# Routed experts of a mixture-of-experts kernel: token rows as the stationary operand, gate and up weights split in two parts, one result row per token and rank

### Which function is being tuned?

```python
def _swiglu(t, wg, wu, wd):
    return (jax.nn.silu(t @ wg) * (t @ wu)) @ wd

def _moe(h, router_w, router_bias, exp_wg, exp_wu, exp_wd, sh_wg, sh_wu, sh_wd):
    ...
    gates = jnp.einsum('tk,tke->te', w, jax.nn.one_hot(eidx, N_EXPERTS)).astype(t.dtype)
    def add_expert(acc, xs):
        g_e, wg_e, wu_e, wd_e = xs
        return acc + g_e[:, None] * _swiglu(t, wg_e, wu_e, wd_e), None
    out, _ = lax.scan(add_expert, _swiglu(t, sh_wg, sh_wu, sh_wd),
                      (gates.T, exp_wg, exp_wu, exp_wd))

zl = _post_norm(zl, _mix_out(...), mod_l[2], ln1_g[l], ln1_b[l])
zl = _post_norm(zl, _moe(_modulate(zl, mod_l[3], mod_l[4]), *moe_p), mod_l[5], ln2_g[l], ln2_b[l])
```

### What does the change do?

The three weight arrays of the experts are laid out on the host as one array with 6144 values per partition and expert. ScalarE rounds all of them to float32r (high), VectorE subtracts (rest, written over the raw weights); there are two buffers for the high parts and four for raw and rest. In a block the turned token rows are the stationary operand, in two parts, and gate and up weights move, 256 columns at a time, in three terms. The hidden rows are then turned on TensorE, and the weight of the token is applied there. The modulation is applied to rows before they are stored to DRAM. Each token has four result rows in DRAM, one per rank; the scatter writes and no longer adds; gather and scatter have an index bound that leaves unused places out. The gate is applied at the end, where the four ranks of each tile and a base tile are loaded and summed. Long runs of removed lines are cut after their first; the functions above show them.

```diff
-        zn_dram = nc.dram_tensor("zn_rows", [SEQ + P, D], F32, kind="Internal").ap()
-        acc_dram = nc.dram_tensor("acc_rows", [SEQ + P, D], F32, kind="Internal").ap()
+        h2_dram = nc.dram_tensor("h2_rows", [SEQ, D], F32, kind="Internal").ap()
+        base_dram = nc.dram_tensor("base_rows", [SEQ, D], F32, kind="Internal").ap()
+        rank_dram = nc.dram_tensor("rank_rows", [TOPK * SEQ + P, D], F32, kind="Internal").ap()
...
+        raw_at = [OA, OC + 2048, OB, OB + EW]
+        slots_f32 = layer(F32, [(f"raw{n}", at, EW) for n, at in enumerate(raw_at)])
+        slots_f32r = layer(F32R, [(f"low{n}", at, EW) for n, at in enumerate(raw_at)]
+                           + [(f"high{n}", at, EW) for n, at in enumerate((OF, OD))]
+                           + [("row_parts", OA + 8192, 2 * D), ("hidden_parts", OD + 8192 + 512, 512)])
...
+            def expert(e, slot):
+                for n in range(3):
+                    piece = slice(2048 * n, 2048 * (n + 1))
+                    sp.dma_start(raw[slot][:, piece], exp_w[e][:, piece]).then_inc(weights_in[slot], 16)
 
             sp.wait_ge(proj_done, LT)
-            expert(0, 1)
-            expert(1, 2)
+            expert(0, 0)
+            expert(1, 1)
+            for t in range(LT):
+                sp.wait_ge(down_used, 2 * t + 2)
+                sp.dma_start(base_dram[t * P:(t + 1) * P, :], z1[:, t, :]).then_inc(acc_out, 16)
+            sp.wait_ge(acc_out, 16 * LT)
+            sp.wait_ge(ids_ready, 1)
+            expert(2, 2)
+            expert(3, 3)
...
+            sp.wait_ge(gathered, total * 16 + 32)
+            sp.wait_ge(x_lo_ready, total * 2 + 2)
+            sp.wait_ge(scattered, total * 16 + 32)
             for t in range(LT):
-                sp.dma_start(z1[:, t, :], acc_dram[t * P:(t + 1) * P, :]).then_inc(acc_in[t], 16)
+                for k in range(TOPK):
+                    a = k * SEQ + t * P
+                    sp.dma_start(ranks[t][:, k, :], rank_dram[a:a + P, :]).then_inc(ranks_in[t], 16)
...
-            def turn_rows(first=False):
+            def turn_rows():
                 for k in range(KD):
                     mm = nc.tensor.transpose(bank(2 + k // 4, P, (k % 4) * P), xe[:, k * P:(k + 1) * P], ident)
-                    if first and k == 0:
-                        mm.then_inc(edown, 1)
                 mm.then_inc(xT_done, 1)
 
+            def block(b, s):
+                ups = [v[:, 0:4096].rearrange("p (f k c) -> p f k c", f=2, k=KD) for v in (high[s % 2], low[s])]
+                downs = [v[:, 4096:EW].rearrange("p (k c) -> p k c", k=2) for v in (high[s % 2], low[s])]
+                pe.wait_ge(x_lo_ready, b * 2 + 2)
+                for f in range(2):
+                    for k in range(KD):
+                        for term, (a, w) in enumerate(((x_hi, ups[0]), (x_hi, ups[1]), (x_lo, ups[0]))):
+                            mm = nc.tensor.matmul(bank(f, 256), a[:, k, :], w[:, f, k, :], start=k == 0 and term == 0,
+                                                  stop=k == KD - 1 and term == 2)
+                    mm.then_inc(eup_done, 1)
+                pe.wait_ge(h_ready, b * 2 + 1)
+                nc.tensor.transpose(bank(6, P), hE[:, 0, :], ident).then_inc(hT_done, 1)
+                pe.wait_ge(gathered, b * 16 + 32)
+                turn_rows()
+                pe.wait_ge(h_ready, b * 2 + 2)
+                nc.tensor.transpose(bank(7, P), hE[:, 1, :], ident).then_inc(hT_done, 1)
+                pe.wait_ge(y_ready, b + 1)
+                for k in range(2):
+                    pe.wait_ge(h_lo_ready, b * 2 + k + 1)
+                    for h in range(2):
+                        for term, (a, w) in enumerate(((h_hi, downs[0]), (h_hi, downs[1]), (h_lo, downs[0]))):
+                            mm = nc.tensor.matmul(bank(4 + h), a[:, k, :], w[:, k, HALVES[h]],
+                                                  start=k == 0 and term == 0, stop=k == 1 and term == 2)
+                mm.then_inc(edown, 1)
+
+            def expert(e, s):
+                pe.wait_ge(low_ready, e * 3 + 1)
+                n, before = table(pe, e)
+                with pe.Fori(0, n) as j:
+                    block(before + j, s)
+
             pe.wait_ge(gathered, 16)
-            turn_rows(first=True)
+            turn_rows()
+            pe.wait_ge(first_low, 3)
             with pe.Fori(0, E // 4) as g:
                 for s in range(4):
-                    slot = (s + 1) % 4
...
+                    expert(4 * g + s, s)
...
+            def round_weights(s, pieces):
+                for n in pieces:
+                    piece = slice(2048 * n, 2048 * (n + 1))
+                    nc.scalar.copy(high[s % 2][:, piece], raw[s][:, piece]).then_inc(high_ready, 1)
+
+            def round_rows(n):
+                nc.scalar.copy(x_hi[:, 4 * n:4 * n + 4, :], bank(2 + n).rearrange("p (k t) -> p k t", k=4)).then_inc(x_hi_ready, 1)
+
+            def keep_down():
+                for h in range(2):
+                    ins = nc.scalar.copy(ye[:, HALVES[h]], bank(4 + h))
+                ins.then_inc(y_ready, 1)
+
+            act.wait_ge(logitsT_done, 2)
+            act.wait_ge(up_done, 4)
+            act.wait_ge(weights_in[0], 48)
+            round_weights(0, range(3))
+            act.wait_ge(down_done, 2 * LT)
+            act.wait_ge(weights_in[1], 48)
+            round_weights(1, range(3))
             act.wait_ge(ids_ready, 1)
             act.wait_ge(xT_done, 1)
-            keep_rows()
-            act.wait_ge(acc_out, 16 * LT)
-            with act.Fori(0, E // 4) as g:
+            round_rows(0)
+            round_rows(1)
+            act.wait_ge(down_used, 2 * LT)
+
+            def block(b, s):
+                for f in range(2):
+                    act.wait_ge(eup_done, b * 2 + f + 1)
+                    nc.scalar.activation(silE[:, f, :], bank(f, P), ACT.Silu).then_inc(esil, 1)
+                    if f == 0:
+                        act.wait_ge(scattered, b * 16 + 16)
+                        keep_down()
+                for f in range(2):
+                    act.wait_ge(hT_done, b * 2 + f + 1)
+                    nc.scalar.copy(h_hi[:, f, :], bank(6 + f, P)).then_inc(h_hi_ready, 1)
+                    act.wait_ge(xT_done, b + 2)
+                    round_rows(f)
+
+            def expert(e, s, uses):
+                n, before = table(act, e)
+                with act.Fori(0, n) as j:
+                    block(before + j, s)
+                if uses is None:
+                    return
+                after = act.value_load(nb_tab[0:1, bass.ds(E + e + 1, 1)], min_val=1, max_val=BLOCKS)
+                act.wait_ge(weights_in[(s + 2) % 4], uses * 48)
+                round_weights((s + 2) % 4, (0, 1))
+                act.wait_ge(edown, after)
+                round_weights((s + 2) % 4, (2,))
+
+            with act.Fori(0, E // 4 - 1) as g:
                 for s in range(4):
-                    slot = (s + 1) % 4
...
+                    expert(4 * g + s, s, g + 1 if s < 2 else g + 2)
+            for s in range(4):
+                expert(E - 4 + s, s, E // 4 if s < 2 else None)
+            total = act.value_load(nb_tab[0:1, 2 * E:2 * E + 1], min_val=1, max_val=BLOCKS)
+            act.wait_ge(edown, total)
+            act.wait_ge(scattered, total * 16 + 16)
+            keep_down()
...
-                                                ALU.subtract, ALU.mult).then_inc(zst_ready, 1)
+                        if i == 0:
+                            dve.wait_ge(mod_row_ready, 2)
+                        row = zst[:, i % 2, :]
+                        then(nc.vector.scalar_tensor_tensor(row, z, mv[:, i, 0:1], mod_row[:, 1, :], ALU.subtract, ALU.mult))
+                        nc.vector.scalar_tensor_tensor(row, row, rstd[:, i:i + 1], mod_row[:, 0, :],
+                                                       ALU.mult, ALU.add).then_inc(zst_ready, 1)
...
-            then(ts(ids[:, :], bank(7, NB), -1.0, cst[:, C_SPARE:C_SPARE + 1], ALU.mult, ALU.add))
-            V.tensor_copy(wts[:, 0:NB], bank(7, NB, NB)).then_inc(ids_ready, 1)
+            V.tensor_copy(ids[:, 0:1], cst[:, C_SPARE:C_SPARE + 1])
+            then(ts(ids[:, 1:], bank(7, NB), -1.0, cst[:, C_SPARE:C_SPARE + 1], ALU.mult, ALU.add))
+            V.tensor_copy(wts[:, 0:NB], bank(7, NB, NB))
+            then(ts(rows_of[:, :], ids[:, 1:], TOPK * SEQ, 1, ALU.bitwise_and, ALU.logical_shift_right))
+            then(ts(spare_of[:, :], ids[:, 1:], SEQ - 1, None, ALU.bitwise_and))
+            tt(rows_of[:, :], rows_of[:, :], spare_of[:, :], ALU.add).then_inc(ids_ready, 1)
             start_sums(1, 2)
 
-
...
+            def rest_of_weights(s, rounded):
+                for n in range(3):
+                    piece = slice(2048 * n, 2048 * (n + 1))
+                    dve.wait_ge(high_ready, rounded + n + 1)
+                    tt(low[s][:, piece], raw[s][:, piece], high[s % 2][:, piece].bitcast(F32), ALU.subtract)\
```

(125 more changed lines are left out.)

203 lines of the change are left out of this document (77 added, 126 removed).

### Where does the old version spend its time?

One profiled execution on the slowest core, in us unless ns is written; L12 is line 12 of the kernel. 1 busy time (PEld: TensorE's weight loads), 2 busy tenths in 40 slices (PEclk: granted clock), 3 DMA queues, 4 the chain that ended last, 5 costly groups with the idle time before them and its releaser, 6 DMA issues.

```text
span 1550.8 us, 24970 instructions
## 1 busy us (share of the span) xinstructions
PE 1423.3 (92%) x8773; PEld 1121.5 (72%) x8774; DVE 892.1 (58%) x1783; ACT 420.8 (27%) x844; POOL 364.3 (23%) x515
## 2 busy tenths in 40 slices
PE   4999998999999989999999899999999999999950
PEld 1654457878988878744434588899988989999950
DVE  5238648888788776344518655545454545454446
ACT  0221033334333335211210133313232232232212
POOL 1001036010000100034320033333332333333337
PEclk9999998999999999999999999999999999999985
DMA  9715410000000001340151799959699798885453
GB/s 320 285 55 169 157 45 1 1 1 1 1 1 1 1 1 48 118 181 28 41 203 55 258 295 337 339 112 303 168 345 287 221 291 241 259 251 108 95 138 160
DMA packets 132191, 229.64 MB, mean 148 GB/s; under 512 B 6269, under 2 KB 99830, under 8 KB 132086
## 3 DMA queue, kind: packets, MB, share of 16 engines
q1 hardware_dynamic: 116262, 170.67, 31.7%
q0 software_dynamic: 15872, 58.20, 15.9%
HBM read 187.96 MB, written 42.47 MB: 149 GB/s over the span
## 4 chain that ended last, share of the span: by engine, by line
PE 59%; DMA 21%; DVE 10%; issue 3%; POOL 2%; DVEq 1%; ACT 1%; SPq 1%; POOLq 0%; ACTq 0%
DMA acc_rows<-arena,id_out 19%; PE psum L633 9%; PE psum L1285 6%; PE psum L524 6%; PE psum L1134 5%; PE psum L644 4%; PE psum L548 4%; PE psum L1177 3%; PE psum L1122 3%; PE psum L1265 2%; PE psum L1267 2%; PE psum L1266 2%; DVE nmax L1642 2%; DVE arena L1523 2%; DVE arena L905 2%
## 5 line engine op out<-in xcount | busy, mean ns | idle before, releaser
L633 PEld LDWEIGHTS psum<-arena 128*128 128x128 f32 x2432 | 277.6, 193 | 13.5 <-issue 9.8
L633 PE MATMUL psum<-arena 128*128 128x128 f32 x2432 | 280.6, 276 | 5.7 <-issue 4.0
L905 DVE SCALAR_TENSOR_TENSOR arena<-psum,w_now,gates 128x512 f32<-128x512 f32 x108 | 76.1, 746 | 187.9 <-DMA acc_rows<-arena,id_out 168.3
L644 PE MATMUL psum<-parts 128*128 128x512 f32 x648 | 163.2, 401 | 15.0 <-DVE parts L898 14.9
L1285 PE MATMUL psum<-arena 128*128 128x64 f32 x1280 | 158.7, 272 | 0.0
L1285 PEld LDWEIGHTS psum<-arena 128*128 128x128 f32 x1280 | 154.9, 194 | 0.5 <-issue 0.5
L644 PEld LDWEIGHTS psum<-parts 128*128 128x128 f32 x648 | 118.3, 189 | 41.2 <-DVE parts L898 18.5
L1642 DVE TENSOR_REDUCE nmax<-psum 128x1 f32<-128x1280 f32 x64 | 95.3, 1488 | 52.6 <-PE psum L1267 52.4
L696 ACT ACTIVATE arena<-psum 128x128 f32<-128x128 f32 x108 | 29.9, 277 | 350.7 <-PE psum L633 350.7
L633 PEld LDWEIGHTS psum<-arena,arena_b 128*128 128x128 f32 x1024 | 116.2, 192 | 3.5 <-issue 2.9
L633 PE MATMUL psum<-arena,arena_b 128*128 128x128 f32 x1024 | 117.2, 275 | 1.0 <-issue 1.0
(11 more groups left out here) (255 smaller groups left out, 2126.0 us busy)
## 6 DMA issues: line engine op xcount, KB each, us to landing
arena<-in_exp_wg SPq DMA_DIRECT2D x24, 1024.0 KB, 8.1
arena<-in_exp_wu SPq DMA_DIRECT2D x24, 1024.0 KB, 12.0
arena<-in_exp_wd SPq DMA_DIRECT2D x24, 1024.0 KB, 15.4
arena<-in_ada_w SPq DMA_DIRECT2D x19, 1024.0 KB, 5.2
arena_b<-in_exp_wg SPq DMA_DIRECT2D x8, 1024.0 KB, 8.9
arena_b<-in_exp_wu SPq DMA_DIRECT2D x8, 1024.0 KB, 11.9
arena_b<-in_exp_wd SPq DMA_DIRECT2D x8, 1024.0 KB, 15.4
arena_b<-in_ada_w SPq DMA_DIRECT2D x5, 1024.0 KB, 12.3
```

Of the source, the lines that this page charges most:

```text
L633: mm = nc.tensor.matmul(bank(f, P, m * P), w[:, k, f * P:(f + 1) * P], xeT[:, k, :], start=k == 0, stop=k == KD - 1)
L644: mm = nc.tensor.matmul(bank(4 + h), a[:, k, :], w[:, k, HALVES[h]], start=k == 0 and term == 0, stop=k == 1 and term == 2)
L905: ins = stt(ye[:, HALVES[h]], bank(4 + h), w_now[:, 0:1], gates[:, 1, HALVES[h]], ALU.mult, ALU.mult)
```

### What were the times without the change?

| | |
|---|---|
| median of three runs | 1549.4 us (1549.0 to 1554.44) |
| span of the profiled execution | 1550.8 us |
| TensorE (PE) busy | 1423.3 us (92%) |
| VectorE (DVE) busy | 892.1 us (58%) |
| ScalarE (ACT) busy | 420.8 us (27%) |
| GpSimd (POOL) busy | 364.3 us (23%) |
| HBM read, written | 187.96 MB, 42.47 MB |

### Did it help?

Change in run time: +5.4%.

The changed kernel takes 1634.5 us (median of three runs, 1634.4 to 1635.9) against 1549.4 before: a ratio of 1.0545, 95% interval 1.0521 to 1.0569. It is slower by 85 us. The forecast was slower too, but by 39 us, and its range ended at 1618.

The account below looks back on a forecast made before the run. TensorE was taken to limit the expert loop, waiting on splits queued between experts. From 1549 us, 3 less for the loop, 38 more for the end and 4 more before the loop gave 1588 us, range 1555 to 1618.

Parts of the forecast that it names:

- The step that failed: the end: After the loop: four more VectorE passes over each of eight tiles, 1.2 to 1.5 us each, plus 38 us.
- The part before the loop: Before the expert loop: row copies of the modulation and the first splits add about 4 us.
- The loop: Expert loop: TensorE waits some 3 us on 30 experts followed by a split; 609 us against 612, hardly a gain.
- a block without a split after it: Expert loop: 24 blocks take 9.5 us each, with 5.5 for gate and up and 2.75 for down.
- one with it: Expert loop: 30 blocks followed by a split take about 12.7 us each, TensorE waiting some 3 us.
- The scatter and gather: Expert loop: scatter without addition and skipped places relieve DMA, but are no longer needed on the path; no size given.
- The direction: Whole kernel: slower, 1588 us against 1549, with chance 0.80.
- the rival: Expert loop: split hides, only 1 us per expert lost, loop 545 us, kernel about 1525 us; chance of faster 0.15.

### Why the prediction failed, and where it held

**The cause of the result.** The kernel is 82 us slower by the two profiled spans, and 70 of them arise after the last expert matmul: 124.3 us there against 54.4. There the four result rows of each token are now summed and gated, tile by tile, which an accumulating scatter did before. With these sums and the gate left out, on both engines, the stretch took 67.6 us: 57 us go with the arithmetic, and 13 stay for the loading of 16 MB more, which is hidden as long as the arithmetic is there. A tile took 4.1 us before and takes 12.4 now. The arithmetic costs so much because VectorE and GpSimd did not do it side by side. In the changed kernel GpSimd sums two of the four ranks (2.33 us a tile), and VectorE stood still 4.3 us a tile for it. With this pair sum moved one tile earlier in GpSimd's queue the waits were all but gone (2.3 us in all against 31.6), and a tile still took 11.66 us: two of VectorE's passes, of 1.22 us each, now took 2.71 and 3.25, for each met a GpSimd pass and ended 1.1 us after it. With the pair sum given to VectorE, the busier engine, a tile took 10.9 us and the end 12.5 us less.

**The step that failed: the end.** The prediction said that the end gets four more VectorE passes over each of eight tiles, by 1.2 to 1.5 us each, and hence 38 us in all. (By these figures 32 passes are 38 to 48 us; the 32 that it gives as the lower end is a slip.) The four passes were sized rightly, at 1.22 us. What failed is the tacit step that GpSimd's new pass and its old one run beside VectorE's, so that VectorE's own work would set the pace. That work is 8.2 us a tile, and the pace was 12.4, of which the order of the queues made 0.7 and the exclusion the rest. Eight times 4.2 us is 33 us, about the 32 that the prediction is short of at this place. A run free of the exclusion was not made, so the 8.2 is a sum of rows. The rows of the kernel before showed it, had they been read so: the final gain pass took 1492 ns on average in the end, where VectorE passes of that size took 1.22 us in the loop. In its timeline a GpSimd pass runs from 1523.04 to 1524.85, and the gain pass, begun at 1524.39, ends at 1525.93, again 1.1 us after GpSimd's.

The Trainium skill states this in "SBUF — State Buffer", section "Who interferes with whom": a VectorE instruction with two SBUF inputs contends with a GpSimd instruction that reads SBUF, the pair of ports is held for a whole instruction, and the other one blocks fully. The traces agree: beside a GpSimd pass of 2048 columns, one VectorE instruction took 4.92 us, and 0.71 without it.

**The part before the loop** was put at 4 us and took 29.6, a term too small by 26. Three things are in it.

First, the modulation is now applied to the rows themselves, by a second VectorE pass. It made a chain of VectorE and GpSimd the limit of a stage that TensorE had bound: 15.96 us a tile against 14.61, and without the pass 14.61 again, with the next stage 8.8 us sooner. Together with the matmuls that spread the modulation over the partitions, whose share is argued, this is 12.7 us.

Second, between there and the turning of the first rows 11.1 us were added, again by exclusion: three VectorE passes of the index lists took 14.1 us where they take 2.6. With the split of the first expert's weights moved from GpSimd to VectorE they fell back to that, the lists were ready 12.2 us sooner, and the loop began 6.9 us sooner.

Third, TensorE waits 7.6 us after the first rows are turned, where it waited 1.75: the weights of the second expert are split in the queues ahead of the rows. With VectorE's part of that all but left out the wait was 6.0 us. The rest is ScalarE's rounding, by the rows of that run: the rows were turned at 905.5 us, and ScalarE rounded them at 909.5, after 5.5 us of weights.

**The loop** was forecast at 609 us and took 594. Its mechanism held: the split of 6144 values stands in the queues between two experts, and TensorE waits for the hidden rows behind it. In sizes, a block without a split after it took 10.0 us, not 9.5 (gate and up 5.75 and not 5.5, down 3.15 and not 2.75), and one with it 11.7, not 12.7. ScalarE's three pieces took 5.5 us and not 6.3, VectorE's 6.7 and not 7.3, and TensorE waited 0.8 us each time (22.2 us in 29 waits) and not 3. So a split costs 1.7 us, where the forecast had 3.2. That 609 came so near is in part luck, for the 612 us that it was set against held 31 us beyond 54 blocks of 10.76, a term that the sum left out; 30 blocks of 11.7 and 24 of 10.0 are 591 of the 594. With the rests of the weights all but left out the loop took 567 us, 45 less than before; the rests take 27 of these back.

**The scatter and gather** were judged a relief of DMA that the path did not need. They became much cheaper: in the loop the software queue moved 33.3 MB for 56.1, a scatter landed after 3.9 us for 9.8, a gather after 4.3 for 6.9. But in the kernel before, the chain of waits ran through the scatter for 48% of the loop. Its rows (start, length, what):

```profile
1117.94 10.51 DMA acc_rows<-arena,id_out
...
1130.72 10.39 DMA acc_rows<-arena,id_out
...
1143.38 10.37 DMA acc_rows<-arena,id_out
```

From one scatter to the next it is 12.7 us there, for VectorE makes the next result only when the last scatter has landed (168 us of waits in the loop), while a block of TensorE took 10.76. TensorE was busy for 592 of the 612 us all the same, so the relief was worth 20 us at most by itself. With blocks of 10.0 to 11.7 us a scatter of that length would have stood in the way of the cheaper matmuls. That is argued from these rows; the old scatter was not run with the new matmuls.

**The direction and the rival.** Slower was right, but by 39 us where it was 85: the loop was 15 us better than forecast, the end 32 and the part before the loop 26 worse. The rival, that the split hides and the kernel ends at 1525 us, did not come about. Of its terms, the 1 us that it let each split cost was nearer to the 1.7 measured than the forecast's 3.2; but its block of 9.5 us took 10.0, and even with the rests all but left out the loop kept 567 us, not 545.

### What carries over to other kernels?

Before work is shared out between VectorE and GpSimd, look for the places where a long GpSimd pass falls beside a VectorE pass that reads two operands from SBUF. There count both, one after the other, and compare the sum with the pace of the stage; a faster engine doing it all can be the quicker way, as the pair sum showed. An accumulation that a DMA does behind matmuls can cost next to nothing (TensorE was busy for 592 of 612 us beside it), and the same sum at the end of the kernel, with no matmul left to hide it, is paid in full: here 70 us, against 18 gained in the loop. And a reordering that removes a wait without moving the pace says that the wait was not the limit: look for the time inside the neighbours' records.

### What did the runs show of the hardware?

- A blocked instruction shows no idle time: its record is longer. One VectorE instruction took 0.71 us alone and 4.92 beside a GpSimd pass, and one of 1.22 took 2.71 and 3.25. Busy time therefore holds waiting, and comparing the mean of one form between stages is a way to see it. It works on GpSimd's side too: with VectorE's rests of the weights all but left out, GpSimd was busy for 152 us of the loop and not 218, with the same 324 instructions.
- VectorE's batch statistics, which read one operand, took 0.69 us in the end of the kernel before, with a GpSimd pass beside them, and 0.69 in the changed kernel, where GpSimd waited.
- GpSimd adds two tiles of 128 x 1024 in 2.33 us, VectorE in 1.22.
- A float32r matmul of 256 columns took 0.120 us in the loop (5.75 / 48), one of 512 columns 0.229 before (2.75 / 12), each with its own weight load. The granted clock was 1.00 in the loop, the level of 2.4 GHz, in spite of the waits.
